# The merge gates of a hybrid encoder block as seven half-size products

## The chip, the cores and the metric

The kernel runs on one Trainium2 chip, on 8 cores, as one program launch. Each core computes 1024 tokens of the output: four sequences of 2048 tokens, each split over two cores. The cores exchange nothing. The metric is the device time of the slowest core in microseconds (us); lower is better.

## The reference, cut to what matters

Each token passes a mixer with two branches, an output projection, a SwiGLU layer and a gated embedding. The change touches the mixer's merge, with `D_MODEL` = 2048 and `MIX_A` = `MIX_B` = 1024:

```python
h = rms_norm(x, g_pre_mix[i])
proj = h @ w_in[i]                                       # (B, S, IN_COLS)
(a_x, a_b, a_c, q, k, v, og, a_lr, gate_a, gate_b) = jnp.split(proj, split_idx, axis=-1)
y_a = short_conv_branch(a_x, a_b, a_c, conv_w[i], w_a_out[i])          # (B, S, D)
y_b = gla_branch(q, k, v, og, a_lr, w_alpha_up[i], b_alpha_up[i], gla_head_gain[i], w_b_out[i])
mix = jax.nn.sigmoid(gate_a) * y_a + jax.nn.sigmoid(gate_b) * y_b
x = x + rms_norm(mix @ w_mix_out[i], g_post_mix[i])
```

`gate_a` and `gate_b` are two projections of h (2048 values in) to 2048 columns each. Each branch ends in a projection from 1024 to 2048 (`@ w_out`).

## The kernel before

The kernel is written engine by engine, with semaphore flags between them, so each engine's order is the order in which its function (`tensor`, `scalar`, `vector`, `sync`, `pool`) is written. TensorE runs through these stages: norms and prefix state (from 0 us), attention (to about 377 us), short convolution (to about 507), the merge stage with the gates (to about 839), output projection and norms (to about 1019), the SwiGLU hidden layer (to about 1502), its down projection, and the embedding gate.

**Convolution.** The words X, C, B of `WORDS2` stand for three groups of 16 matmuls each (`128x512`, contraction 2048 in 16 steps of 128). n = 0 to 15 counts 8 channel groups times two halves of 512 tokens; B15 is the last group of the stage. VectorE evicts B n into `ua` at L1196 (flag `v_ua`). All read `hT`, the normed input, transposed.

**Merge stage, before.** For each of 16 column chunks `dc` and each half of the tokens there are four groups: `ga` and `gb` (16 matmuls each, on `hT`), `ya` (8, on `ua`) and `yb` (8, on `ubT`). ScalarE turns `ga`, `gb` into sigmoids (L830), VectorE multiplies them with `ya`, `yb` (L1203) and adds the two (L1205) into `mixT`. GpSimd (POOL) issues one weight load of 1.5 MB per chunk (L1540; sizes as they land, bf16) into a ring of three slots; a load waits until the last reader of what lay there is done.

**Hidden layer.** Its gate and up projections (from chunk 4 on) already work as the change will: `seven(n)` takes a 256-column block of weights and all 1024 tokens, cuts both in 2 x 2 blocks, and computes the block product from seven products of 8 matmuls each (56 instead of 64). The order on TensorE is M4, M5, M1, M2, M3, M7, M6. VectorE prepares five weight sums per n (L1267) into seven slots and, once for the stage, five sums of activations (L1272; two of them are written over blocks of the activations themselves). ScalarE copies M4, M5, M1 out of PSUM (L888). POOL combines the copies (L1592, L1595), VectorE forms the rest (L1329, L1331, L1333, L1340), and ScalarE or VectorE uses the four result blocks. M2 adds into the bank of M4, M3 into that of M5, M7 into that of M1, so each waits for the copy (`a_product`) of its bank. Here POOL also issues the loads of 1 MB, three products ahead.

PSUM has 8 banks; `fill` takes the next one in turn and waits until its last content was read.

Of the kernel before, what the change touches and what calls it, by code (L numbers as in the profile page):

```python
# [8 lines left out]
BF16 = mybir.dt.bfloat16  # L9
# [11 lines left out]
RING = 36864  # L21
# [37 lines left out]

PAIRS = 40  # L60
WSUMS = ["M5", "M1", "M2", "M7", "M6"]
# [47 lines left out]
def ring_plan():  # L109
# [3 lines left out]
    sizes += [(("gate", c), 12288) for c in range(16)]  # L113
# [6 lines left out]
    for n, (name, size) in enumerate(sizes):  # L120
        if at + size > RING or name in (("mix", 1), ("ffu", 0), ("fd", 0, 0)):
            at = 0
        if name[0] == "ffs":
# [12 lines left out]
def one_pass(counts):  # L136
# [15 lines left out]
    w_gate = din("w_gate", [16, 128, 6144])  # L152
# [89 lines left out]
    sga = [at(38144 + 2048 * j, 2048) for j in range(2)]  # L242
    sgc = [at(60160 + 2048 * j, 2048) for j in range(2)]
# [104 lines left out]
    def tensor(pe):  # L348
# [172 lines left out]


        for dc in range(16):
            wt = k3(weights(("gate", dc)), 48)
            wa, wga, wbo, wgb = wt[:, 0:8, :], wt[:, 8:24, :], wt[:, 24:32, :], wt[:, 32:48, :]
            w.wait_ge(*loaded(("gate", dc)))
            for half in range(2):
                n, ts = dc * 2 + half, halves(half)
                bk = fill(every, ("ga", n), sig, "a", n)
                group(bk[:, :], [(wga[:, k, :], hT[:, k, ts]) for k in range(16)], "ga", n)  # L530
                bk = fill(every, ("gb", n), sig, "b", n)
                group(bk[:, :], [(wgb[:, k, :], hT[:, k, ts]) for k in range(16)], "gb", n)
# [6 lines left out]
                group(bk[:, :], [(wbo[:, k, :], ubT[:, k, ts]) for k in range(8)], "yb", n)  # L539
# [45 lines left out]
        def product(n, name, out, lhs, rhs, start):  # L585
            group(out[:, :], [(lhs[:, k, :], rhs[:, k, :]) for k in range(8)], n, name, start=start, stop=True, again=not start)

        def seven(n):

            (a11, _), (_, a22) = weight_blocks(n)  # L590
            (b11, b12), (b21, b22) = half_blocks()
            ws = [wslot[(5 * n + m) % 7] for m in range(5)]
            bk = fill(every, (n, "b"), comb, n, "r2")
            w.wait_ge(*loaded(("ffs", n)))
            w.wait_ge(hsum, "21-11")
            product(n, "M4", bk, a22, b21, True)
            bk = fill(every, (n, "c"), comb, n, "r1")
            w.wait_ge(wsum, n, 0)
            product(n, "M5", bk, ws[0], b22, True)
            bk = fill(every, (n, "a"), comb, n, "C11")  # L600
            w.wait_ge(wsum, n, 1)
            product(n, "M1", bk, ws[1], hsA, True)
            w.wait_ge(prod, n, "M4")
            w.wait_ge(wsum, n, 2)
            product(n, "M2", bank(n, "b"), ws[2], b11, False)
            w.wait_ge(prod, n, "M5")
            w.wait_ge(hsum, "12-22")
            product(n, "M3", bank(n, "c"), a11, b12, False)
            w.wait_ge(prod, n, "M1")
            w.wait_ge(wsum, n, 3)  # L610
            product(n, "M7", bank(n, "a"), ws[3], hsB, False)
            bk = fill(every, (n, "d"), comb, n, "C22")
            w.wait_ge(wsum, n, 4)
            product(n, "M6", bk, ws[4], hsC, True)

        for n in range(PAIRS):
            seven(n)
# [59 lines left out]
    def scalar(a):  # L677
# [147 lines left out]
        for n in range(32):  # L825
            for which, src, out in (("a", "ga", sga[n % 2]), ("b", "gb", sgc[n % 2])):
                w.wait_ge(mm, src, n)
                if n >= 2:
                    w.wait_ge(mixe, n - 2)
                a.activation(out=out, in_=bank(src, n)[:, :], func=AF.Sigmoid).then_inc(sig.sem, sig.up(which, n))  # L830
# [877 lines left out]
```

## Time and profile before

| | us |
|---|---|
| median of 3 runs | 1979.87 (1979.6 to 2014.97) |
| the profiled execution, its own time | 1975.82 |
| its span, slowest core (others from 1965.3) | 1974.3 |
| PE busy | 1913.0 (97%) |
| DVE (VectorE) busy | 824.1 (42%) |
| ACT (ScalarE) busy | 549.5 (28%) |
| POOL (GpSimd) busy | 259.3 (13%) |

The profile shows the slowest core. The span runs from its first to its last instruction; the time is 1.5 us longer. PE is TensorE's matmuls, SP issues plain loads and stores. A time in brackets behind a row is how long the engine had been idle ahead of it, and behind the arrow what released it. Durations overlap from row to row, since a row's end is that of its results.

### The profile page before, as it was taken

The page shows a single profiled execution, that of the slowest core. Times are in us where ns is not written, and L with a number is a line of the kernel's source. Part 1 is how long each engine was busy: PE and PEld are TensorE (multiplying, and loading weights), DVE is VectorE, ACT ScalarE, POOL GpSimd, SP SyncE. Part 2 cuts the span into 40 slices and gives each one's busy share as a digit, 9 for nine tenths or more (in the row PEclk, how much of TensorE's full clock was granted, in tenths as well). Part 3 has the DMA queues.
Part 4 walks back from the last instruction along what each step waited for, and adds up shares of the span by engine and source line. Part 5 has one row for each costly group of instructions (what it writes and reads, how often), then busy time and mean ns, then how long its engine had stood idle before and what let it go on. Part 6 is the DMA issues. An engine that isn't in the chain of part 4 may idle for free.

```text
span 1974.3 us, 26777 instructions; the slowest of 8 cores (1965.3 to 1974.3 us)
## 1 busy us (share of the span) xinstructions
PE 1913.0 (97%) x9744; PEld 908.5 (46%) x9744; DVE 824.1 (42%) x1275; ACT 549.5 (28%) x1110; POOL 259.3 (13%) x265
## 2 busy tenths in 40 slices
PE   5999999999999999999999999999999999998896
PEld 3644555544444444444444444444444444444442
DVE  5746666433221122124655556656552101006416
ACT  4744554200111111114712222222221001005645
POOL 0011111000000000000012213223221000000233
PEclk9999999999999999999999999999999999999998
DMA  9830324645645475366755546536546554567264
GB/s 252 222 53 1 47 41 62 100 65 86 117 64 89 72 116 88 58 113 147 216 88 87 93 70 113 86 65 107 88 84 108 90 87 73 86 128 168 41 97 171
DMA packets 49804, 194.27 MB, mean 98 GB/s; under 512 B 3307, under 2 KB 4715, under 8 KB 43660
## 3 DMA queue, kind: packets, MB, share of 16 engines
q0 software_dynamic: 38688, 137.44, 44.2%
q1 hardware_dynamic: 10988, 55.13, 8.7%
q8 instruction: 81, 1.33, 0.3%
q14 instruction: 47, 0.39, 0.1%
HBM read 313.20 MB, written 16.78 MB: 167 GB/s over the span
## 4 chain that ended last, share of the span: by engine, by line
PE 93%; DMA 4%; DVE 1%; issue 1%; ACT 1%; DVEq 0%; POOL 0%; SPq 0%; ACTq 0%; POOLq 0%
PE bank L365 91%; DMA arena<-w_ple 2%; PE bank L371 1%; DMA arena<-w_k 1%; DMA arena<-w_fd 1%; DVE arena L1029 1%; DMA arena<-xp 0%; DVE arena L1389 0%; DVEq L1625 0%; ACT arena L985 0%; ACT arena L850 0%; ACT arena L971 0%; PE bank L445 0%; ACT arena L969 0%; PE bank L446 0%
## 5 line engine op out<-in xcount | busy, mean ns | idle before, releaser
L365 PE MATMUL bank<-arena 128*128 128x512 bf16 (+3 forms) x9024 | 1879.8, 369 | 23.1 <-DVE arena L1029 11.3
L365 PEld LDWEIGHTS bank<-arena 128*128 128x128 bf16 (+1 forms) x9024 | 862.2, 98 | 1007.5 <-issue 48.3
L1267 DVE TENSOR_TENSOR arena<-arena 128x1024 bf16<-128x1024 bf16 x200 | 140.1, 722 | 53.0 <-PE bank L365 41.7
L1203 DVE TENSOR_TENSOR arena<-bank,arena 128x512 f32<-128x512 f32 x64 | 44.3, 692 | 263.7 <-PE bank L365 263.7
L836 ACT ACTIVATE arena<-bank 128x512 bf16<-128x512 f32 x64 | 38.1, 595 | 342.9 <-DVE arena L1351 267.2
L888 ACT ACTIVATE arena<-bank 128x512 f32<-128x512 f32 x120 | 71.6, 596 | 209.4 <-PE bank L365 202.6
L1351 DVE TENSOR_TENSOR arena<-bank,arena 128x512 f32<-128x512 f32 x32 | 22.0, 690 | 251.6 <-PE bank L365 251.6
L830 ACT ACTIVATE arena<-bank 128x512 f32<-128x512 f32 x64 | 38.2, 597 | 285.7 <-PE bank L365 285.7
L1029 DVE TENSOR_TENSOR arena<-bank,arena 128x1024 bf16<-128x1024 bf16 x64 | 74.9, 1216 | 18.9 <-PE bank L371 18.9
L1592 POOL TENSOR_TENSOR arena<-arena 128x512 f32<-128x512 f32 x40 | 50.8, 1270 | 231.3 <-ACT arena L888 231.2
L371 PE MATMUL bank<-arena 128*128 128x128 bf16 x656 | 50.4, 226 | 20.5 <-DVE arena L1057 18.0
L1540 POOL DMA_DIRECT2D arena<-w_ffu x44 | 32.2, 733 | 242.2 <-PE bank L365 176.4
L371 PEld LDWEIGHTS bank<-arena 128*128 128x128 bf16 x656 | 43.7, 101 | 34.0 <-issue 24.3
L1616 POOL TENSOR_TENSOR arena<-arena 128x512 f32<-128x512 f32 x31 | 46.4, 1502 | 90.7 <-DVE arena L1379 75.9
L1379 DVE TENSOR_TENSOR arena<-bank,arena 128x512 f32<-128x512 f32 x32 | 22.1, 689 | 83.5 <-ACT arena L973 58.3
L1329 DVE TENSOR_TENSOR arena<-bank,arena 128x512 f32<-128x512 f32 x40 | 27.5, 687 | 66.2 <-ACT arena L896 52.4
L1540 POOL DMA_DIRECT2D arena<-w_gate x16 | 12.3, 770 | 322.0 <-PE bank L365 322.0
L1595 POOL TENSOR_TENSOR arena<-arena 128x512 f32<-128x512 f32 x40 | 51.6, 1291 | 19.5 <-ACT arena L888 18.6
L1302 DVE TENSOR_TENSOR arena<-bank,arena 128x512 bf16<-128x512 f32 x40 | 27.6, 691 | 60.4 <-PE bank L365 60.4
L1243 DVE TENSOR_TENSOR arena<-bank,arena 128x512 f32<-128x512 f32 x32 | 22.1, 691 | 67.4 <-PE bank L365 67.4
L1567 POOL TENSOR_TENSOR arena<-arena 128x256 f32<-128x256 f32 x32 | 23.8, 767 | 158.9 <-DVE arena L1128 158.9
L1540 POOL DMA_DIRECT2D arena<-w_fd x16 | 11.9, 746 | 243.7 <-PE bank L365 224.2
(117 smaller groups left out, 967.7 us busy)
## 6 DMA issues: line engine op xcount, KB each, us to landing
arena<-w_ffu POOLq DMA_DIRECT2D x44, 1024.0 KB, 10.1
arena<-w_gate POOLq DMA_DIRECT2D x16, 1536.0 KB, 13.0
arena<-w_fd POOLq DMA_DIRECT2D x16, 1408.0 KB, 13.0
arena<-x SPq DMA_DIRECT2D x16, 1024.0 KB, 10.3
arena<-w_conv POOLq DMA_DIRECT2D x8, 1536.0 KB, 12.9
arena<-xp SPq DMA_DIRECT2D x8, 1024.0 KB, 14.6
arena<-w_mix POOLq DMA_DIRECT2D x4, 2048.0 KB, 17.8
x1s<-arena SPq DMA_DIRECT2D x8, 1024.0 KB, 6.7
```

The costliest lines, as they stand in the source:

```text
L365: ins = pe.matmul(out, lhsT=l, rhs=r, start=(start and j == 0), stop=(stop and j == len(pairs) - 1), skip_group_check=again)
L371: ins = pe.transpose(out=out[:, j * 128:(j + 1) * 128], in_=a, identity=ident)
L830: a.activation(out=out, in_=bank(src, n)[:, :], func=AF.Sigmoid).then_inc(sig.sem, sig.up(which, n))
L836: a.activation(out=jk, in_=bk, func=AF.Square, accum_out=ssqp[:, i, cbk:cbk + 1]).then_inc(fl.sem, fl.up(*key))
L888: a.activation(out=out, in_=bank(n, key)[:, :], func=AF.Copy).then_inc(prod.sem, prod.up(n, name))
L1029: v.tensor_tensor(out=out[:, half * 8:(half + 1) * 8, :], in0=bk[:, :].bitcast(BF16).rearrange("p (k t) -> p k t", k=8), in1=gcol[:, gi, h ...
L1203: v.tensor_tensor(out=g, in0=bank(src, n)[:, :], in1=g, op=ALU.mult).then_inc(gmul.sem, gmul.up(which, n))
L1267: v.tensor_tensor(out=wslot[at_ % 7], in0=x, in1=y, op=op).then_inc(wsum.sem, wsum.up(n, m))
L1540: g.dma_start(out=at(RING_LO + lo, hi - lo, BF16), in_=src, max_dma_last_dim=8192).then_inc(fl.sem, fl.up(n, by=16))
L1592: g.tensor_tensor(out=P4[n % 2], in0=P4[n % 2], in1=P5, op=ALU.subtract).then_inc(pdif.sem, pdif.up(n, "t"))
L1595: g.tensor_tensor(out=P1, in0=P1, in1=P4[n % 2], op=ALU.add).then_inc(pdif.sem, pdif.up(n, "q"))
L1616: g.tensor_tensor(out=out, in0=src, in1=gbs[s], op=ALU.mult).then_inc(egain.sem, egain.up(m))
```

## The change

- The gate projections are taken in pairs of chunks: `seven` now serves both stages, described by a `Stage` (`gates`, `up`). A pair `gp` (8 of them) is `seven` for gate A (n = 2gp), `seven` for gate B (n = 2gp + 1), then four times `ya`, `yb` of 8 matmuls each, as before.
- Weights come in three loads of 1 MB per pair (`ga`, `gb`, `y`), in three fixed places of the ring; the six slots for weight sums take the ring's last 12 KB per partition.
- ScalarE copies three products per n and takes four sigmoids. POOL forms two sums per n, between the loads. VectorE forms five weight sums and four combinations per n; the five sums of activations stand behind the evictions of B11 to B15.
- Each of the four result blocks has its own tile for the sigmoid. On SP the four gain loads and the residual tile 0 wait for the last M6, and residual tile 1 for the end of the stage, where before the first five were issued at its start. The first `w_mix` load is issued behind pair 4's loads, before it was issued behind chunk 11.

The core of the diff (the rest renames keys so that both stages share the helpers):

```diff
-    sizes += [(("gate", c), 12288) for c in range(16)]
+    sizes += [((kind, c), 8192) for c in range(8) for kind in ("ga", "gb", "y")]
...
+    in_ring = [RING_LO + 24576 + 2048 * j for j in range(6)]
+    gates = stage("g", hT, (60160, 62208, 64256, 66304), in_ring, 0, (75008, 177408, 185600))
...
-        for dc in range(16):
-            wt = k3(weights(("gate", dc)), 48)
-            wa, wga, wbo, wgb = wt[:, 0:8, :], wt[:, 8:24, :], wt[:, 24:32, :], wt[:, 32:48, :]
-            w.wait_ge(*loaded(("gate", dc)))
-            for half in range(2):
-                n, ts = dc * 2 + half, halves(half)
-                bk = fill(every, ("ga", n), sig, "a", n)
-                group(bk[:, :], [(wga[:, k, :], hT[:, k, ts]) for k in range(16)], "ga", n)
-                bk = fill(every, ("gb", n), sig, "b", n)
-                group(bk[:, :], [(wgb[:, k, :], hT[:, k, ts]) for k in range(16)], "gb", n)
+        for gp in range(8):
+            seven(gates, 2 * gp)
+            seven(gates, 2 * gp + 1)
+            wt = weights(("y", gp)).rearrange("p (y c k m) -> p y c k m", y=2, c=2, k=8)
+            w.wait_ge(*loaded(("y", gp)))
+            for j in range(4):
+                n, ts = gp * 4 + j, halves(j % 2)
                 bk = fill(every, ("ya", n), gmul, "a", n)
                 w.wait_ge(uav, 15)
-                group(bk[:, :], [(wa[:, k, :], ua[:, k, ts]) for k in range(8)], "ya", n)
+                group(bk[:, :], [(wt[:, 0, j // 2, k, :], ua[:, k, ts]) for k in range(8)], "ya", n)
...
+        for n in range(16):
+            if n >= 2:
+                w.wait_ge(comb, "g", n - 2, "C11")
+            copy_out(gates, n, "M4", "b", gates.p4[n % 2])
+            if n % 2 == 1:
+                w.wait_ge(comb, "g", n - 1, "C22")
+                merge_gate(n - 1, "22", gates.p1)
+            if n >= 1:
+                w.wait_ge(sig, n - 1, "11")
+            copy_out(gates, n, "M5", "c", gates.p5)
+            if n >= 1:
+                w.wait_ge(sig, n - 1, "22")
+            copy_out(gates, n, "M1", "a", gates.p1)
+            w.wait_ge(mm, "g", n, "M2")
+            merge_gate(n, "21", bank("g", n, "b")[:, :])
+            w.wait_ge(mm, "g", n, "M3")
+            merge_gate(n, "12", bank("g", n, "c")[:, :])
+            w.wait_ge(comb, "g", n, "C11")
+            merge_gate(n, "11", gates.p5)
+            if n % 2 == 1:
+                w.wait_ge(comb, "g", n, "C22")
+                merge_gate(n, "22", gates.p1)
...
+                if n in (11, 12, 13):
+                    half_sum(gates, {11: "11+22", 12: "21+22", 13: "11+12"}[n])
+                elif n == 14:
+                    w.wait_ge(hsum, "g", "21+22")
+                    half_sum(gates, "21-11")
+                    for m in range(5):
+                        weight_sum(gates, 0, m)
...
+        w.wait_ge(mm, "B", 15)
+        w.wait_ge(hsum, "g", "11+12")
+        half_sum(gates, "12-22")
+        for gp in range(8):
+            for n in (2 * gp, 2 * gp + 1):
+                if n % 2 == 0:
+                    for m in range(3):
+                        weight_sum(gates, n + 1, m)
+                w.wait_ge(mm, "g", n, "M3")
+                w.wait_ge(sig, n, "12")
+                rest(gates, n)
+                if n % 2 == 0:
+                    weight_sum(gates, n + 1, 3)
+                block_11(gates, n)
+                if n % 2 == 0:
+                    weight_sum(gates, n + 1, 4)
+                block_22(gates, n)
...
+                if gp < 7:
+                    for m in ((0,), (1,), (2,), (3, 4))[j]:
+                        weight_sum(gates, 2 * gp + 2, m)
...
+        for j, kind in enumerate(("ga", "gb", "y")):
+            load((kind, 0), w_gate[j])
+        for c in range(8):
+            for j, kind in enumerate(("ga", "gb", "y")):
+                if j < 2:
+                    product_sums(gates, 2 * c + j)
+                if c < 7:
+                    load((kind, c + 1), w_gate[3 * c + 3 + j])
+            if c == 4:
                 w.wait_ge(uav, 15)
                 load(("mix", 0), w_mix[0])
```

A load waits for the last reader of its place. So `ga` 0 waits for B13, `gb` 0 and `y` 0 for B15 (parts of conv 7 lay there); later `ga` and `gb` wait for M3 of the product that they replace and its fifth weight sum, `y` for the pair's last `yb`.

On TensorE, at the start of the merge stage, there stood before (from the last 15 matmuls of B15; then `ga`, `gb`, `ya`, `yb` of half 0 and `ga`, `gb` of half 1):

```order
600 L365 MATMUL bank0<-arena 128x512 x15
601 L365 MATMUL bank0<-arena 128x512 [waits ld_w0,v_ua]
602 L365 MATMUL bank0<-arena 128x512 x15
603 L365 MATMUL bank1<-arena 128x512 [waits a_ux]
604 L365 MATMUL bank1<-arena 128x512 x15
605 L365 MATMUL bank2<-arena 128x512 [waits v_u]
606 L365 MATMUL bank2<-arena 128x512 x7
607 L365 MATMUL bank3<-arena 128x512 [waits v_u_edge]
608 L365 MATMUL bank3<-arena 128x512 x7
609 L365 MATMUL bank4<-arena 128x512 [waits v_u_edge]
610 L365 MATMUL bank4<-arena 128x512 x15
```

and now (M4, M5, M1, M2 and M3 of n = 0, then, from row 615, M4 and M5 of n = 1):

```order
601 L383 MATMUL bank0<-arena 128x512 [waits v_ua,ld_w0,v_half_sum]
602 L383 MATMUL bank0<-arena 128x512 x7
603 L383 MATMUL bank1<-arena 128x512 [waits a_ux,v_weight_sum]
604 L383 MATMUL bank1<-arena 128x512 x7
605 L383 MATMUL bank2<-arena 128x512 [waits v_u,v_weight_sum]
...
607 L383 MATMUL bank0<-arena 128x512 [waits a_product,v_weight_sum]
608 L383 MATMUL bank0<-arena 128x512 x7
609 L383 MATMUL bank1<-arena 128x512 [waits a_product,v_half_sum]
...
615 L383 MATMUL bank4<-arena 128x512 [waits v_u_edge,ld_w1]
616 L383 MATMUL bank4<-arena 128x512 x7
617 L383 MATMUL bank5<-arena 128x512 [waits v_u_edge,v_weight_sum]
```

The first group of the stage still waits for VectorE's last eviction of the convolution (`v_ua`); groups of 16 have become groups of 8, which wait for VectorE's sums and for ScalarE's copies, and the second load (`ld_w1`) is needed seven groups in.

On VectorE, around the end of the convolution, there stood before (eviction of B14, then n = 15 and the first merge multiplications):

```order
450 L1196 TENSOR_TENSOR arena<-bank,arena 128x512 [waits mm_groups,v_conv_y]
451 L1178 COPY arena<-arena 128x2
452 L1181 TENSOR_TENSOR arena<-bank,arena 128x512 [waits mm_groups,a_ux]
453 L1190 TENSOR_SCALAR arena<-arena 128x512 [waits v_u_edge,v_u,v_ua]
454 L1193 SCALAR_TENSOR_TENSOR arena<-arena 128x512 [waits v_conv_y] x2
455 L1196 TENSOR_TENSOR arena<-bank,arena 128x512 [waits mm_groups,v_conv_y]
456 L1203 TENSOR_TENSOR arena<-bank,arena 128x512 [waits mm_groups,a_sigmoid] x2
457 L1205 TENSOR_TENSOR arena<-arena 128x512 [waits v_gate_mul]
```

and now (L1146 is a sum of activations, L1141 a weight sum, L1253 the eviction that was L1196, L1265 and L1267 combine products):

```order
453 L1253 TENSOR_TENSOR arena<-bank,arena 128x512 [waits mm_groups,v_conv_y]
454 L1146 TENSOR_TENSOR arena<-arena 128x8x512 [waits v_half_sum]
455 L1141 TENSOR_TENSOR arena<-arena 128x1024 [waits ld_w0]
456 L1141 TENSOR_TENSOR arena<-arena 128x1024 x4
457 L1235 COPY arena<-arena 128x2
458 L1238 TENSOR_TENSOR arena<-bank,arena 128x512 [waits mm_groups,a_ux]
...
461 L1253 TENSOR_TENSOR arena<-bank,arena 128x512 [waits mm_groups,v_conv_y]
462 L1146 TENSOR_TENSOR arena<-arena 128x8x512 [waits v_half_sum]
463 L1141 TENSOR_TENSOR arena<-arena 128x1024 [waits ld_w1]
464 L1141 TENSOR_TENSOR arena<-arena 128x1024 [waits mm_groups,v_weight_sum] x2
465 L1265 TENSOR_TENSOR arena<-bank,arena 128x512 [waits mm_groups,a_sigmoid,g_product_sum]
466 L1267 TENSOR_TENSOR arena<-arena,bank 128x512 [waits v_product_sum]
```

Six sums now stand between the eviction of B14 and the work on C15, one more behind the eviction of B15, and then a weight sum that waits for the load of `gb` 0 stands ahead of the combination of n = 0.

## Rows read from the trace of the kernel before

**Rows 1.** The page's part 4: shares of the last-ending chain by engine.

```profile
PE 93%; DMA 4%; DVE 1%; issue 1%; ACT 1%; DVEq 0%; POOL 0%; SPq 0%; ACTq 0%; POOLq 0%
```

**Rows 2.** The chain in order of time: start us, us, what.

```profile
507.47 421.47 PE bank L365 x1952
...
1115.45 24.17 PE bank L365 x112
1139.74 24.17 PE bank L365 x112
...
1285.45 464.49 PE bank L365 x2152
```

**Rows 3.** Waits of PE, 507.5 to 960 us: us in total, times, longest.

```profile
PE bank L365 <- DVE arena L1029: 2.3, 1, 2.3
PE bank L365 <- DVE arena L1196: 1.0, 1, 1.0
```

**Rows 4.** Timeline, end of convolution: start us, us, what [idle before <-releaser].

```profile
485.49 0.78 POOL L1540 DMA_DIRECT2D arena<-w_gate  x1 [20.75 <-PE bank L365]
...
496.28 0.69 DVE L1196 TENSOR_TENSOR arena<-bank,arena 128x512 bf16<-128x512 f32 x1 [0.39 <-PE bank L365]
496.88 0.16 DVE L1178 COPY arena<-arena 128x2 f32<-128x2 f32 x1
...
503.18 0.69 DVE L1181 TENSOR_TENSOR arena<-bank,arena 128x512 f32<-128x512 f32 x1 [6.14 <-PE bank L365]
...
506.63 0.69 DVE L1196 TENSOR_TENSOR arena<-bank,arena 128x512 bf16<-128x512 f32 x1 [0.39 <-PE bank L365]
507.01 0.77 POOL L1540 DMA_DIRECT2D arena<-w_gate  x1 [20.75 <-PE bank L365]
```

**Rows 5.** Timeline, VectorE's activation and weight sums ahead of the hidden layer.

```profile
1005.62 4.68 DVE L1272 TENSOR_TENSOR arena<-arena 128x4096 bf16<-128x4096 bf16 x2
...
1014.73 1.89 DVE L1267 TENSOR_TENSOR arena<-arena 128x1024 bf16<-128x1024 bf16 x3
```

**Rows 6.** Timeline, `seven` n = 2 of the hidden layer and the first copy of n = 3.

```profile
1044.64 0.60 ACT L888 ACTIVATE arena<-bank 128x512 f32<-128x512 f32 x1 [8.04 <-PE bank L365]
...
1047.12 1.26 POOL L1592 TENSOR_TENSOR arena<-arena 128x512 f32<-128x512 f32 x1 [6.40 <-ACT arena L888]
...
1052.32 0.69 DVE L1329 TENSOR_TENSOR arena<-bank,arena 128x512 f32<-128x512 f32 x1 [3.39 <-ACT arena L896]
...
1056.73 0.60 ACT L888 ACTIVATE arena<-bank 128x512 f32<-128x512 f32 x1 [1.60 <-PE bank L365]
```

**Rows 7.** POOL's product sums, all 40 of each: ns min/median/max.

```profile
L1592 POOL TENSOR_TENSOR arena<-arena x40: 1253/1256/1697, 1022.9 to 1495.2; 128x512 f32<-128x512 f32 x40
...
L1595 POOL TENSOR_TENSOR arena<-arena x40: 1261/1264/1772, 1024.8 to 1497.0; 128x512 f32<-128x512 f32 x40
```

**Rows 8.** The two `w_ffu` loads issued back to back at 894.9 and 895.6.

```profile
L1540 POOL DMA_DIRECT2D arena<-w_ffu x2: 696/708/721, 894.9 to 895.6; - x2
...
DMA to landing us min/median/max: 9.4/12.4/15.5
```

**Rows 9.** The 16 `w_gate` loads: from issue to landing.

```profile
DMA to landing us min/median/max: 12.3/13.0/16.8
```

**Rows 10.** Two late hand-overs inside the hidden layer, from the timeline.

```profile
1185.35 0.74 POOL L1540 DMA_DIRECT2D arena<-w_ffu  x1 [8.65 <-DVE arena L1267]
...
1353.80 1.90 DVE L1267 TENSOR_TENSOR arena<-arena 128x1024 bf16<-128x1024 bf16 x3 [3.92 <-DMA arena<-w_ffu]
```

**Rows 11.** Windows: busy us of PE, PEld, DVE, ACT, POOL, then granted clock, DMA share, GB/s.

```profile
507.50:839.50 332.00, 332.00 (x1539) 150.54 (x1540) 65.22 (x95) 39.49 (x65) 11.84 (x16) 1.00 0.55 89
...
955.00:960.00 5.00, 4.46 (x14) 1.73 (x15) 3.39 (x4) 1.69 (x3) 0.00 (x0) 0.66 1.02 225
...
1020.00:1500.00 480.00, 480.00 (x2237) 217.99 (x2236) 288.17 (x440) 121.24 (x208) 130.34 (x118) 1.00 0.52 87
```

**Rows 12.** Waits of PE over the whole span, on the embedding's weight loads.

```profile
PE bank L365 <- DMA arena<-w_ple: 5.7, 2, 4.7
```

More of the change, by code:

```diff
@@ L1 @@
 import numpy as np
+from collections import namedtuple
 from contextlib import ExitStack
@@ L520, in tensor, with product @@
                     group(bk[:, :], [(wb[:, k, :], hT[:, k, halves(half)]) for k in range(16)], "B", n)
-        for dc in range(16):
-            wt = k3(weights(("gate", dc)), 48)
-            wa, wga, wbo, wgb = wt[:, 0:8, :], wt[:, 8:24, :], wt[:, 24:32, :], wt[:, 32:48, :]
-            w.wait_ge(*loaded(("gate", dc)))
-            for half in range(2):
-                n, ts = dc * 2 + half, halves(half)
-                bk = fill(every, ("ga", n), sig, "a", n)
-                group(bk[:, :], [(wga[:, k, :], hT[:, k, ts]) for k in range(16)], "ga", n)
-                bk = fill(every, ("gb", n), sig, "b", n)
-                group(bk[:, :], [(wgb[:, k, :], hT[:, k, ts]) for k in range(16)], "gb", n)
+        def product(st, n, name, out, lhs, rhs, start):
+            group(out[:, :], [(lhs[:, k, :], rhs[:, k, :]) for k in range(8)], st.tag, n, name, start=start, stop=True, again=not start)
@@ new lines, in seven @@
+        def seven(st, n):
+            t = st.tag
+            (a11, _), (_, a22) = weight_blocks(st, n)
+            (b11, _), (_, b22) = st.blocks
+            ws = [slot_of(st, n, m) for m in range(5)]
+            bk = fill(every, (t, n, "b"), comb, t, n, "r2")
+            w.wait_ge(*loaded(load_of(st, n)))
+            w.wait_ge(hsum, t, "21-11")
+            product(st, n, "M4", bk, a22, st.hs["21-11"], True)
+            bk = fill(every, (t, n, "c"), comb, t, n, "r1")
+            w.wait_ge(wsum, t, n, 0)
+            product(st, n, "M5", bk, ws[0], b22, True)
+            bk = fill(every, (t, n, "a"), comb, t, n, "C11")
+            w.wait_ge(wsum, t, n, 1)
+            product(st, n, "M1", bk, ws[1], st.hs["11+22"], True)
+            w.wait_ge(prod, t, n, "M4")
+            w.wait_ge(wsum, t, n, 2)
+            product(st, n, "M2", bank(t, n, "b"), ws[2], b11, False)
+            w.wait_ge(prod, t, n, "M5")
+            w.wait_ge(hsum, t, "12-22")
+            product(st, n, "M3", bank(t, n, "c"), a11, st.hs["12-22"], False)
+            w.wait_ge(prod, t, n, "M1")
+            w.wait_ge(wsum, t, n, 3)
+            product(st, n, "M7", bank(t, n, "a"), ws[3], st.hs["21+22"], False)
+            bk = fill(every, (t, n, "d"), comb, t, n, "C22")
+            w.wait_ge(wsum, t, n, 4)
+            product(st, n, "M6", bk, ws[4], st.hs["11+12"], True)
@@ L538, in tensor @@
                     w.wait_ge(ubTe, t)
-                group(bk[:, :], [(wbo[:, k, :], ubT[:, k, ts]) for k in range(8)], "yb", n)
+                group(bk[:, :], [(wt[:, 1, j // 2, k, :], ubT[:, k, ts]) for k in range(8)], "yb", n)
         def post_flip(stage, turn, i, xn_s):
@@ L584, in tensor @@
             ff_up(fc, 1)
[L585 to L614, printed above, removed]
         for n in range(PAIRS):
-            seven(n)
+            seven(up, n)
             if n % 2 == 1 and 3 <= n // 2 < 11:
@@ L1458, in sync @@
         residual(2)
+        w.wait_ge(mixe, 31)
+        residual(1)
         for j in range(8):
@@ L1578, in pool, with product_sums @@
                 load(("conv", n // 2), w_conv[n // 2])
-        for c in range(16):
-            load(("gate", c), w_gate[c])
-            if c == 11:
+        def product_sums(st, n):
+            p4 = st.p4[n % 2]
+            w.wait_ge(prod, st.tag, n, "M5")
+            g.tensor_tensor(out=p4, in0=p4, in1=st.p5, op=ALU.subtract).then_inc(pdif.sem, pdif.up(st.tag, n, "t"))
+            w.wait_ge(prod, st.tag, n, "M1")
+            w.wait_ge(pdif, st.tag, n, "t")
+            g.tensor_tensor(out=st.p1, in0=st.p1, in1=p4, op=ALU.add).then_inc(pdif.sem, pdif.up(st.tag, n, "q"))
+        for j, kind in enumerate(("ga", "gb", "y")):
[7 more added lines that the diff above has]
+            if c == 4:
                 w.wait_ge(uav, 15)
```

214 lines of the change are left out of this document (113 added, 101 removed).

## Prediction

> **What bounds the kernel now.** I read the chain that ended last first: 93% of the span is TensorE [rows 1]. Then the chain in order of time around the merge stage: one unbroken piece of TensorE work begins with the stage at 507.47 and runs 421 us, over all of the stage's 1536 matmuls and 416 more [rows 2]. TensorE's waits agree: between 507.5 and 960 us it waits for others twice, 3.3 us together, and only 1.0 of it (for VectorE's eviction of B15) concerns this stage, at its first group [rows 3]. In the windows the other engines are mostly idle there: VectorE is busy 65 of 332 us, ScalarE 39, POOL 12, at granted clock 1.00 [rows 11]. So a matmul less in this stage is its own duration less in the span, as long as the new work of the others stays under TensorE's.
>
> **What is removed.** For two chunks the stage had four units (chunk, half) of 16 + 16 + 8 + 8 = 48 matmuls, 192. Now it has 2 x 7 x 8 = 112 for the gates and 64 for `ya`, `yb`, 176. Over 8 pairs 128 matmuls go, all `128x512`. Their price comes from the hidden layer, which already runs `seven`: a pair of them is 112 matmuls in 24.17 us, 0.2158 us each; the piece with the merge stage gives 421.47 / 1952 = 0.2159 [rows 2]. So small groups cost no more than groups of 16, and 128 x 0.2158 = **27.6 us** go from TensorE.
>
> **What is added, engine by engine.** The hidden layer is the nearest row for all of it. Its 480 us hold 40 `seven`s, with VectorE busy 288, ScalarE 121, POOL 130, and TensorE without a wait [rows 11]; the piece of 464 us is unbroken [rows 2]. The new stage holds 16 `seven`s in 332 - 27.6 = 304 us, so less than half the density. VectorE: 65 us as before plus 80 weight sums of about 0.6 (three took 1.89), five activation sums of 2.3 to 2.4 (two took 4.68) and 64 combinations of 0.69 [rows 5, 6]: 65 + 48 + 12 + 44 = 169 us. ScalarE: 39 + 48 copies of 0.60 = 68 us. POOL: 12 + 32 sums of 1.26 + 8 more loads of about 0.7 = 58 us [rows 6, 7, 8]. No engine becomes the bound; what matters is latency, at three places.
>
> *The entry.* VectorE now has an activation sum and five weight sums between the evictions of B14 and B15. The eviction frees it at 496.88 (where the small copy begins); 2.3 to 2.4 for the sum and 5 x 0.6 plus a tail of 0.1 for the others end at 502.4, the small copy at 502.5; the work on C15 starts at 503.18 [rows 4, 5]. Free by 0.6 us, and what would be late next is the eviction of B15 and with it the first product. The load of `ga` 0 goes out where `w_gate` did, at 485.49, and lands 9.4 (1 MB) to 13.0 (the median for 1.5 MB) later: at most 498.5, before VectorE wants it (499.3) [rows 4, 8, 9]. The three earlier activation sums, behind B11 to B13, lie in idle time of 6 us per n [rows 4]. So the first product starts at 507.47 as before, with the same wait of 1.0. The sum "12-22", behind the eviction of B15 (about 507.3), ends by 509.8; M3 wants it at 507.47 + 4 x 1.73 = 514.4.
>
> *The second load.* `gb` 0 must wait for B15: issued at 507.01 like the third `w_gate` before, now with `y` 0 right behind and no SP loads beside it. Two such loads back to back landed 9.4 and 15.5 us after issue [rows 8]. So `gb` 0 is there at 516.4 (I take this row, as it is the same pair of issues) and `y` 0 at 523.3, wanted at 507.47 + 24.2 = 531.7. M4 of n = 1 wants `gb` 0 at 507.47 + 7 x 1.73 = 519.6, 3.2 us later, and M5, 1.7 us further on, the weight sum that VectorE makes 0.7 after landing. VectorE stands at that weight sum from 509.8 on, with the combination of n = 0 queued behind it; ScalarE's copy of n = 1's M4 is behind that. From the landing it takes 1.9 (three weight sums) + 1.4 + 0.6 + 0.7 to C11, 0.6 + 0.6 on ScalarE: 5.9 us, 522.3, and M2 of n = 1 wants it at 524.8. Reserve 2.5 us. Cost taken: 0; upper bound: the slowest `w_gate` landing, 16.8 [rows 9], below as a rival.
>
> *The steady pair.* Counting from the pair's first matmul T: in the hidden layer n = 2 begins at 1042.8 (its first copy at 1044.64, less 0.1 and 1.73). POOL's first sum starts 4.3 later, VectorE's first combination 9.5 later, held by ScalarE's use of block 12, and the copy of the next n's M4 begins 13.9 later and ends at 14.5 [rows 6]. TensorE's M2 of the next n wants that copy at T + 10 x 1.726 = T + 17.3: **reserve 2.8 us**. The merge stage has the same orders and durations there, a sigmoid for a silu. Between B's `seven` and the next A's lie 13.8 us of `ya`, `yb`, in which VectorE needs at most 3 x 0.69 + 2 x 0.6 = 3.3 us per 3.45. The loads: `ga` is issued at T + 8.6, wanted by VectorE at T + 27.7; `gb` at T + 20.7, wanted at T + 38; `y` at T + 38, wanted at T + 62. Each has at least 17 us, 1 MB takes about 10. The 2 MB of `w_mix`, put between the loads of pairs 5 and 6, adds about 12 (6.1 us per further MB [rows 8]) to one `ga`, which then arrives about when VectorE wants it, and 9 us before TensorE does.
>
> The exit is as it was: the last `yb` and its multiplication end the stage, and the first 2 MB of `w_mix` are long there. SP's gains and residual tile 0 start at the last M6, 17 us before the first eviction that wants a gain; eight free banks give 27 us more. Residual tile 1 starts at the end of the stage, 69 us (20 groups of 3.45) before its use.
>
> **The sum.** Span 1974.3 - 27.6 = 1946.7 us. Its own time 1975.82 lies 1.5 above the span: 1948.2. That execution was 4.05 us under the median of the runs shown, 1979.87; the forecast for the median is 1979.87 - 27.6 = **1952 us** (1952.3).
>
> **The rivals.**
>
> *The second load is late (0.10).* For: it was the slowest of 16 (16.8) that was issued at just this place [rows 9]. Against: it had 1.5 MB, and SP's loads beside it. At 16.8 it lands at 523.8: TensorE waits 4.2, then 0.8 for the copy behind it, and the clock may drop as in the slice 955 to 960, behind a wait of 2.3 us: granted clock 0.66 over 5 us [rows 3, 11], the lower of its two levels for part of it, 1.7 us of work lost. Together 6.7: 1959 us.
>
> *Every pair waits for a copy: slower than before (0.01).* Block 12, POOL's sum, VectorE's combination, C11, ScalarE's copy of M4 is one chain; past 2.8 us of lateness TensorE waits once per pair, and from 2.8 + 27.6 / 8 = 6.3 us on the kernel is slower than before. At 7.3 us it loses 8 x 4.5 = 36 us: 1988 us. For: POOL's sums vary, up to 1.70 and 1.77 instead of 1.26 [rows 7], and in the hidden layer POOL once stood 8.65 us at a load, VectorE 3.92 us at a late weight [rows 10]. Against: both lie inside pieces without any wait of TensorE [rows 2], and the merge stage has twice the distance between such chains.
>
> The Trainium skill (SBUF — State Buffer, Who interferes with whom) says that a VectorE instruction with two SBUF inputs contends with a GpSimd instruction that reads SBUF, and that one blocks the other for its whole length. By that rule both of POOL's sums could each wait for a weight sum of 0.6, 1.2 us per `seven`. Slowest rows against medians, 0.44 and 0.51 us more [rows 7], are within it; either way it is less than the reserve, so that this rule alone costs nothing.
>
> *A little of this per pair (0.05):* up to 1 us of waits each, 8 us in all: 1953 to 1960.
>
> *The gain is lost later (0.04).* The embedding's weight loads already hold TensorE 5.7 us [rows 12]; if they did not move with it, they would take back as much again: 1958. Against: each load waits for a slot that TensorE frees, so they move along.
>
> **Chances.** All gain kept: 0.80, at 1952, own range 1948 to 1956 for the 4 us by which single executions differ. A gain over 2% (39.6 us) would need 12 us beyond the removed matmuls and has no row that offers it: 0.01. Slower by over 2% needs 67 us of new waits: 0.01. So within 2%, which is about what a measurement of this kernel can tell from no change, 0.98. The range reaches to the late load and the small waits: 1946 to 1960.
>
> **What would show it.** Per pair the chain should advance by 176 x 0.2158 = 38.0 us; the last gate eviction should come near 812. TensorE's wait at the first group should stay 1.0; no wait for `v_weight_sum`, `a_product` or `w_gate`; the landing of the second load under 12.5. A first wait above 1.0 would convict the six sums at the entry; a wait of equal size in each pair, ScalarE's copies. If the stage shrinks by 27.6 and the span does not, the later stages took it back.

## The result, and the profile after

| | before | after |
|---|---|---|
| median, us | 1979.73 | 1952.61 |
| the profiled execution, its own time | 1975.82 | 1951.39 |
| its span, slowest core | 1974.3 | 1949.9 |
| DVE / ACT / POOL busy | 824.1 / 549.5 / 259.3 | 922.8 / 578.1 / 304.9 |

The ratio is 0.9864, with a 95% interval of 0.9851 to 0.9878: 27 us faster, clear of the interval, but within the 2% that counts as the same. Some executions of every kernel showed a lower granted clock on one die and took longer, five of *again* and *again2* by only 20 us (1970 instead of 1950; with them these runs' ratios to the kernel before are 0.9925 and 0.9897, without them both are 0.986), and each time below is the median of the others. The forecast was 1952 us, with bounds of 1946 and 1960.

The page after, part 1 (busy us, share of the span, instructions):

```profile
PE 1886.4 (97%) x9616; PEld 896.6 (46%) x9616; DVE 922.8 (47%) x1424; ACT 578.1 (30%) x1158; POOL 304.9 (16%) x305
```

128 matmuls fewer; VectorE has 99 us more work, ScalarE 29, POOL 46 (the estimates: 104, 29, 46). The chain in order of time, of the kernel after (its slowest core began the stage 2.3 us later than the core of [rows 2]):

```profile
508.69 0.70 DVE arena L1253
509.39 0.35 issue
509.74 393.84 PE bank L383 x1824
903.58 0.89 PE bank L389 x16
```

This answers to the piece of 421.47 us in [rows 2]: again unbroken from the stage's first matmul into the norms, now with 1824 = 1952 - 128 matmuls, at the same 0.2159 us each. 421.47 - 393.84 = **27.63 us**. And TensorE's waits, 480 to 960 us, answer to [rows 3]:

```profile
PE bank L383 <- DVE arena L1068: 2.3, 1, 2.3
PE bank L383 <- DVE arena L1253: 1.2, 1, 1.2
```

Nothing in it comes from a weight sum, a copy or a load, on any of the 8 cores. The first wait (L1253) grew from 1.0 to 1.2 or 1.3 on all 8 cores. The entry, as a timeline, answers to [rows 4]:

```profile
498.32 0.69 DVE L1253 TENSOR_TENSOR arena<-bank,arena 128x512 bf16<-128x512 f32 x1 [0.39 <-PE bank L383]
498.93 2.28 DVE L1146 TENSOR_TENSOR arena<-arena 128x4096 bf16<-128x4096 bf16 x1
501.13 3.09 DVE L1141 TENSOR_TENSOR arena<-arena 128x1024 bf16<-128x1024 bf16 x5
501.75 0.60 ACT L834 ACTIVATE arena<-bank 128x512 f32<-128x512 f32 x1 [10.21 <-PE bank L383]
504.14 0.16 DVE L1235 COPY arena<-arena 128x2 f32<-128x2 f32 x1
505.23 0.69 DVE L1238 TENSOR_TENSOR arena<-bank,arena 128x512 f32<-128x512 f32 x1 [0.93 <-PE bank L383]
...
509.06 1.43 POOL L1619 DMA_DIRECT2D arena<-w_gate  x2 [20.79 <-PE bank L383]
...
519.91 1.90 DVE L1141 TENSOR_TENSOR arena<-arena 128x1024 bf16<-128x1024 bf16 x3 [8.34 <-DMA arena<-w_gate]
```

There are two margins to see here. VectorE, with its six sums between B14 and C15, still stood idle 0.93 us ahead of C15. And it waited 8.34 us for the second load, `gb` 0, which landed 10.8 us behind its issue, at 519.9. M4 of n = 1 wanted it at 509.74 + 12.09 = 521.8: 1.9 us to spare. This is the slowest core; over the 8 cores of this execution the same load landed 8.3 to 11.0 us behind its issue, 9.9 on the mean. The last multiplication of the stage began at 814.0, which is the forecast 812 and the 2.3 us of the later start.

To leave the noise of one core's start aside, the table below counts from the start of the last eviction of the convolution, as the mean over the 8 cores of each profile: to the first eviction of the output projection, and to the end. The first column is the merge stage's length plus a constant.

| kernel | stage, us | to the end, us |
|---|---|---|
| before | 336.2 | 1464.3 |
| after | 308.8 | 1438.6 |
| again | 308.8 | 1436.7 |
| again2 | 308.8 | 1436.9 |
| eight | 336.4 | 1465.6 |
| direct | 336.2 | 1464.5 |
| banks | 307.5 | 1437.1 |
| banks2 | 307.7 | 1437.0 |
| y_first | 314.0 | 1442.7 |
| late8 | 335.5 | 1464.9 |

So the stage lost 27.4 us (27.6 less the 0.2 of the first wait), and the kernels ended 25.7 to 27.6 us earlier. The three profiles of the changed kernel agree to 0.1 us in the first column and differ by 1.9 us in the second, so a difference of 1 us can be read from the first column only.

### The profile page after: what moved, and what is told of

It is laid out like the page before. It is cut to its first block, busy times and chain, and to the rows that moved or that the text cites. A ratio compares the mean times of both kernels' runs of the same rounds, so it can differ in the third digit from the quotient of the medians.

```text
span 1949.9 us, 27185 instructions; the slowest of 8 cores (1943.3 to 1949.9 us)
## 1 busy us (share of the span) xinstructions
PE 1886.4 (97%) x9616; PEld 896.6 (46%) x9616; DVE 922.8 (47%) x1424; ACT 578.1 (30%) x1158; POOL 304.9 (16%) x305
## 4 chain that ended last, share of the span: by engine, by line
PE 91%; DMA 5%; DVE 1%; issue 1%; ACT 1%; DVEq 0%; SPq 0%; ACTq 0%; POOLq 0%
PE bank L383 90%; DMA arena<-xp 2%; DMA arena<-x 1%; PE bank L389 1%; DMA arena<-w_ple 1%; DMA arena<-w_fd 1%; DVE arena L1068 1%; ACT arena L738 0%; DVE arena L1466 0%; DVE arena L1096 0%; DVE arena L1109 0%; DVEq L1716 0%; ACT arena L893 0%; DVE arena L1323 0%; ACT arena L1010 0%
## 5 line engine op out<-in xcount | busy, mean ns | idle before, releaser
L383 PE MATMUL bank<-arena 128*128 128x512 bf16 (+2 forms) x8896 | 1853.1, 369 | 24.9 <-DVE arena L1068 11.9
L383 PEld LDWEIGHTS bank<-arena 128*128 128x128 bf16 (+1 forms) x8896 | 850.3, 98 | 994.7 <-issue 51.2
L1141 DVE TENSOR_TENSOR arena<-arena 128x1024 bf16<-128x1024 bf16 x280 | 191.7, 706 | 71.9 <-PE bank L383 48.9
L1428 DVE TENSOR_TENSOR arena<-bank,arena 128x512 f32<-128x512 f32 x32 | 22.1, 691 | 251.9 <-PE bank L383 251.7
L1663 POOL TENSOR_TENSOR arena<-arena 128x512 f32<-128x512 f32 x56 | 71.9, 1285 | 310.1 <-ACT arena L843 310.0
L1265 DVE TENSOR_TENSOR arena<-bank,arena 128x512 f32<-128x512 f32 x56 | 38.5, 687 | 155.1 <-ACT arena L849 87.0
L1666 POOL TENSOR_TENSOR arena<-arena 128x512 f32<-128x512 f32 x56 | 71.3, 1274 | 26.7 <-ACT arena L843 25.2
L1456 DVE TENSOR_TENSOR arena<-bank,arena 128x512 f32<-128x512 f32 x32 | 22.0, 689 | 85.7 <-ACT arena L1012 61.5
L1707 POOL TENSOR_TENSOR arena<-arena 128x512 f32<-128x512 f32 x31 | 46.3, 1499 | 92.2 <-DVE arena L1456 77.4
L1301 DVE TENSOR_TENSOR arena<-bank,arena 128x512 f32<-128x512 f32 x64 | 43.9, 688 | 35.0 <-PE bank L383 35.0
L1385 DVE TENSOR_TENSOR arena<-bank,arena 128x512 bf16<-128x512 f32 x40 | 27.6, 690 | 59.7 <-PE bank L383 59.7
L1344 DVE TENSOR_TENSOR arena<-bank,arena 128x512 f32<-128x512 f32 x32 | 22.1, 690 | 67.4 <-PE bank L383 67.4
L1619 POOL DMA_DIRECT2D arena<-w_gate x24 | 17.5, 728 | 204.5 <-PE bank L383 204.5
## 6 DMA issues: line engine op xcount, KB each, us to landing
arena<-w_conv POOLq DMA_DIRECT2D x8, 1536.0 KB, 13.9
```

The lines of the kernel that those rows point to most:

```text
L383: ins = pe.matmul(out, lhsT=l, rhs=r, start=(start and j == 0), stop=(stop and j == len(pairs) - 1), skip_group_check=again)
L1141: v.tensor_tensor(out=slot_of(st, n, m), in0=x, in1=y, op=op).then_inc(wsum.sem, wsum.up(st.tag, n, m))
L1265: v.tensor_tensor(out=st.p1, in0=bank(st.tag, n, "c")[:, :], in1=st.p1, op=ALU.add).then_inc(comb.sem, comb.up(st.tag, n, "r1"))
L1301: v.tensor_tensor(out=g, in0=bank(src, n)[:, :], in1=g, op=ALU.mult).then_inc(gmul.sem, gmul.up(which, n))
L1619: g.dma_start(out=at(RING_LO + lo, hi - lo, BF16), in_=src, max_dma_last_dim=8192).then_inc(fl.sem, fl.up(n, by=16))
L1663: g.tensor_tensor(out=p4, in0=p4, in1=st.p5, op=ALU.subtract).then_inc(pdif.sem, pdif.up(st.tag, n, "t"))
```

## The experiments

**Is it the product count alone?** *eight* computes M4 of each gate twice (16 times 8 more matmuls, the 128 that were removed) and keeps all the rest:

```diff
             w.wait_ge(hsum, t, "21-11")
+            if t == "g":
+                for k in range(8):
+                    pe.matmul(bk[:, :], lhsT=a22[:, k, :], rhs=st.hs["21-11"][:, k, :], start=(k == 0), stop=(k == 7))
             product(st, n, "M4", bk, a22, st.hs["21-11"], True)
```

> The changed kernel, with each merge-gate M4 computed twice into the same bank (the second overwrites the first): 8 products of 8 matmuls instead of 7, so the stage has its 1536 matmuls back, while all the side work of the seven products (weight sums, copies, product sums, three loads of 1 MB) stays. Theory (the gain is the 128 removed matmuls and nothing else, the side work costs nothing): 128 x 0.2158 = 27.6 us more than the changed kernel, 1980 us, ratio to before 1.000 within 0.001. Rival (the side work or the loads cost time, and the product count gave more than 27.6): above 1983. Rival (part of the gain came from the new grouping or loads): below 1977.

*direct* keeps the pairs and the three loads, and computes each block directly (the sums, copies and product sums of the gates are gone; VectorE, ScalarE and POOL lose their parts):

```diff
-            seven(gates, 2 * gp)
-            seven(gates, 2 * gp + 1)
+            direct(2 * gp)
+            direct(2 * gp + 1)
...
+        def direct(n):
+            wt = weights(load_of(gates, n)).rearrange("p (c k m) -> p c k m", c=2, k=16)
+            w.wait_ge(*loaded(load_of(gates, n)))
+            for c in BLOCKS:
+                bk = fill(every, ("g", n, c), sig, n, c)
+                group(bk[:, :], [(wt[:, int(c[0]) - 1, k, :], hT[:, k, halves(int(c[1]) - 1)]) for k in range(16)], "g", n, c)
```

> The changed kernel with its pairs, its three loads of 1 MB and its order of stages, but each gate block computed directly from 16 matmuls (4 blocks, 64 matmuls), with no sums, copies or product sums. Theory (grouping and loads are worth nothing by themselves): 1980 us, ratio to before 1.000 within 0.001. Rival (three loads of 1 MB instead of two of 1.5 MB, or fewer switches of operand, gain or lose): more than 3 us away from 1980. Against the run eight it tells what the side work costs: by the theory 0 to 1 us.

Measured: *eight* 1978.0 us, ratio 1.0003 (0.9993 to 1.0013); *direct* 1976.2, ratio 0.9989 (0.9970 to 1.0009); the kernel before on that chip 1977.1 and the changed one 1950.2. One lies 0.8 us above the kernel before, the other 0.9 below it, and neither can be told from it. The chain of *direct*, in order of time:

```profile
508.12 421.47 PE bank L383 x1952
```

It is the piece of [rows 2] to the hundredth. The chain of *eight* (L554 is the doubled M4):

```profile
509.08 1.89 PE bank L554 x8
510.97 12.09 PE bank L383 x56
523.05 1.73 PE bank L554 x8
524.78 25.90 PE bank L383 x120
550.68 1.73 PE bank L554 x8
552.40 12.09 PE bank L383 x56
```

A pair takes 550.68 - 509.08 = 41.6, or 41.4 between later pairs, the old pair's 192 matmuls. So the grouping and the loads are worth nothing by themselves, and the side work costs the first wait's 0.2 us in the stage (336.4 against 336.2). The gain is the matmul count; *eight* takes all of it back: it is 27.8 us slower than the changed kernel. Both were expected at 1980 us, the level of the first measurement, where the kernel before read 1979.7; relative to the kernel before, the expectation of *eight* held and *direct*, at 0.9989, missed its 0.001 by 0.0001 (its rival, more than 3 us away from 1980, is met only by that level). One part of the expectation failed: *eight* and *direct* should lie 0 to 1 us apart and lie 1.7 apart. Only 0.2 of it is in the stage; where the rest arises is open, so over the whole kernel these runs bound the price of the side work at 1.7 us and don't show it to be nothing.

**Is the first wait the bank?** *banks* starts the stage at PSUM bank 3, which has been free for long:

```diff
+        for _ in range(3):
+            every.next()
         for gp in range(8):
             seven(gates, 2 * gp)
...
+        for _ in range(5):
+            every.next()
```

> The changed kernel with the merge stage beginning at PSUM bank 3 instead of bank 0 (three turns skipped ahead of the stage, five behind it). Bank 0 holds B15, so the first product waits for its eviction: 1.2 us in the changed kernel. Bank 3 was free long before. Theory (that wait is the bank alone, and the first product's other inputs are ready: the sum 21-11 and the load ga 0 by 504 us): TensorE goes from B15 straight into M4, 1.2 us less, 1951.4 us, and no new wait for gb 0, whose landing (10.8 us behind its issue) has 2.0 us of reserve, now 0.8. Rival (the reserve at gb 0 is used up, or VectorE's sum 12-22 comes late): the 1.2 us come back as a wait at M4 of n = 1 or at M3 of n = 0, time as in the run again.

> The changed kernel once more, as the yardstick for the run banks: 1952 to 1953 us, ratio to before 0.986 to 0.987.

> The kernel of the run banks again, with more rounds, because its yardstick was disturbed. In the trace of banks the first wait is gone on all 8 cores. Theory: 1.2 us less than the changed kernel, 1949.0 beside 1950.2. Rival (the time is set by which core began late, and a stall of 1.2 us that all cores share is partly given back behind it, in the waits for the loads of the later stages): 0 to 0.6 less.

> The changed kernel beside banks2 on the same chip: 1950 to 1952.5 us, 0.9865 of the kernel before.

In both traces the first wait is gone on all 8 cores, so it was the bank alone. In *banks* no other took its place in the stage. In *banks2* one did, on core 1, where `gb` 0 landed 12.2 us behind its issue; TensorE's waits in the stage there:

```profile
PE bank L383 <- DMA arena<-w_gate: 0.7, 1, 0.7
PE bank L383 <- ACT arena L848: 0.6, 1, 0.6
```

That is the rival of *banks*, on one core of sixteen: the 1.2 us came back, as a wait for the load and one for the copy behind it (L848), and the stage of this core is as long as that of the changed kernel. On the mean of the cores the stage is 1.1 to 1.3 us shorter (table). But the kernel gained less than the 1.2 us expected: 1949.6 us against 1950.2 on one chip, 1949.0 against 1949.8 on the other (*banks* and *again*, *banks2* and *again2*; medians of 2 to 5 executions, ratios of *banks* and *banks2* to before 0.9859, 0.9846 to 0.9871, and 0.9859, 0.9843 to 0.9875). That is 0.6 and 0.7 us, at or just past the upper edge of the rival of *banks2*; with the two chips thrown together it is 0.3. The executions of one kernel spread by up to 1.2 us here, and the ends in the table are too uneven to decide it, so that neither theory is shown. The expected 1952 to 1953 us of *again* was 2 us too high, as was the level of the kernel before; its ratio held, and *again2* lies 0.2 us under its range. One candidate for what is given back is the next wait, that of 2.3 us in the norms. TensorE's timeline of core 0, first *again2*:

```profile
927.98 7.07 PE L383 MATMUL bank<-arena 128*128 128x512 bf16 x32 [2.31 <-DVE arena L1068]
```

then *banks2*:

```profile
926.65 8.70 PE L383 MATMUL bank<-arena 128*128 128x512 bf16 x32 [2.31 <-DVE arena L1073]
```

The same 32 matmuls behind the same wait take 7.07 us on one core and 8.70 on another, because the granted clock is 1.00 in the one and falls in the other, as in the slice at 0.66 in [rows 11]. Windows of 12 us behind the two such waits of the norms read 0.86 or 0.87 instead of 1.00 in 8 of 16 cases in *banks* and 7 in *banks2*, in 3 in *before*, 4 each in *after* and *again*, 5 each in *again2* and *direct* and 6 in *eight*. Each costs 1.6 us; (7.5 - 4.5) x 1.6 / 8 = 0.6 us on the mean. But the count is 5 in *late4* and 8, 10 and 11 in *y_first*, *late6* and *late8* below, which differ from the changed kernel in the merge stage only, so it can't be said that *banks* caused its 8 and 7; this stays open.

**How much reserve has the chain of a steady pair?** *late4*, *late6* and *late8* put 4, 6 or 8 idle additions into VectorE's part of it, once per pair:

```diff
                 rest(gates, n)
                 if n % 2 == 0:
+                    (a11, a12), _ = weight_blocks(gates, n + 1)
+                    for i in range(8):
+                        w.wait_ge(spare, n, i - 1) if i else None
+                        v.tensor_tensor(out=at(72448, 2048, BF16), in0=a11, in1=a12, op=ALU.add).then_inc(spare.sem, spare.up(n, i))
                     weight_sum(gates, n + 1, 3)
```

> The changed kernel with 4 idle additions on VectorE (each as long as a weight sum, each waiting for the one before, about 0.87 us apart, 3.5 us together; the result is used by nothing) between its combination r2 and the weight sum ahead of C11, for gate A of every pair: the chain to C11, ScalarE's sigmoid of block 11 and its copy of gate B's M4 comes 3.5 us later, 8 times. Theory 1 (the prediction's reserve of 2.8 us, counted from the observed copy of M4 to its use by M2): TensorE waits 0.7 us per pair, 5 to 6 us in all, 1956 to 1958. Theory 2 (the chain has more than that: the copy was waiting for TensorE's M4, not for the chain; C11 stands at T + 12.2 and may come as late as T + 15.9, reserve 3.7): no wait, 1951. Theory 3 (there is no reserve to speak of): 8 x 3.5 = 28 more, 1979.

> As late4, with 6 idle additions, 5.2 us. Theory 1 (reserve 2.8): 2.4 us of waits per pair, 19 in all, 1970. Theory 2 (reserve 3.7): 1.5 per pair, 12 in all, 1963. Theory 3: 42 in all, 1993.

> As late4, with 8 idle additions, 7.0 us. Theory 1 (reserve 2.8): 4.2 us of waits per pair, 33 in all, 1985, slower than the kernel before. Theory 2 (reserve 3.7): 3.3 per pair, 26 in all, 1978, about the kernel before. Theory 3: 56 in all, 2007. In each theory the wait stands at M2 of the second gate of a pair, with the copy of M4 as releaser.

Measured: 1950.2 us (one execution, so without an interval), 1963.1 us (ratio 0.9929, 0.9901 to 0.9958) and 1977.9 us (ratio 1.0004, 0.9992 to 1.0016). TensorE's waits for this copy in the stage, on the slowest core of each, us in total, times, longest; *late4*, then *late6*, then *late8*:

```profile
PE bank L384 <- ACT arena L844: 1.4, 1, 1.4
```

```profile
PE bank L384 <- ACT arena L844: 10.3, 8, 3.2
```

```profile
PE bank L384 <- ACT arena L844: 23.4, 8, 5.3
```

L844 is the copy out of PSUM: the releaser that was named. And the place, in *late8*'s timeline:

```profile
604.23 6.26 DVE L1295 TENSOR_TENSOR arena<-arena 128x1024 bf16<-128x1024 bf16 x8
...
611.01 0.68 DVE L1272 TENSOR_TENSOR arena<-bank,arena 128x512 f32<-128x512 f32 x1
...
611.78 0.63 ACT L850 ACTIVATE arena<-arena 128x512 f32<-128x512 f32 x1 [9.12 <-DVE arena L1272]
...
612.32 0.58 ACT L844 ACTIVATE arena<-bank 128x512 f32<-128x512 f32 x1
...
613.15 27.14 PE L384 MATMUL bank<-arena 128*128 128x512 bf16 x125 [2.55 <-ACT arena L844]
```

C11 (L1272), the sigmoid of block 11 (L850), the copy of M4 (L844), then TensorE: the whole chain in four rows. The additions came 0.77 us apart, not 0.87 (6.2 us for 8). A steady pair's wait of 2.55 us puts the reserve at 6.2 - 2.55 = **3.6 us**; *late6* gives the same, 4.6 - (10.3 - 3.2) / 7 = 3.6, and *late4*, at 3.1, waits in no steady pair, on any core. Theory 2 (3.7) holds, theory 1 (2.8) falls. The first pair can have less: on these slowest cores it waits 1.4, 3.2 and 5.3 us. That goes with `gb` 0. In *late8* the first pair waits 2.6 to 2.8 us, like the others, on the three cores where this load landed within 8.8 us, and 3.7 to 5.3 on the five where it took 9.7 to 11.3; in *late4* it waits on the four cores with 10.6 us or more (1.4 to 1.8) and on none of the other four.

**What does a late second load cost?** *y_first* issues `y` 0 ahead of `gb` 0:

```diff
-        for j, kind in enumerate(("ga", "gb", "y")):
+        for j, kind in ((0, "ga"), (2, "y"), (1, "gb")):
             load((kind, 0), w_gate[j])
```

> The changed kernel with the first loads in the order ga, y, gb instead of ga, gb, y: gb of pair 0 lands behind y. Theory (back to back loads land about 9.8 and 15.9 us behind the first issue; M4 of n = 1 wants gb 12.8 us behind it): TensorE waits about 3 us at M4 of n = 1, then up to 0.8 for the copy behind it, and perhaps 1 to 2 us for a lower clock behind the wait: 4 to 6 us more, 1954 to 1957, all of it in the first pair. Rival (the second load has more reserve than counted): no wait, 1951.

Measured: 1955.3 us (two executions), 5.5 above the changed kernel as measured on two other chips (the kernel before read 1976.9 to 1977.1 on all three). Its timeline, and its windows (columns as in [rows 11]):

```profile
509.15 1.43 POOL L1619 DMA_DIRECT2D arena<-w_gate  x2 [20.79 <-PE bank L383]
...
527.31 1.90 DVE L1141 TENSOR_TENSOR arena<-arena 128x1024 bf16<-128x1024 bf16 x3 [15.65 <-DMA arena<-w_gate]
...
527.35 17.96 PE L383 MATMUL bank<-arena 128*128 128x512 bf16 x74 [5.28 <-DMA arena<-w_gate]
```

```profile
520.00:525.00 5.00, 2.07 (x10) 0.75 (x8) 0.00 (x0) 0.00 (x0) 0.00 (x0) 0.93 0.98 152
525.00:530.00 5.00, 2.65 (x7) 1.00 (x8) 2.58 (x5) 0.00 (x0) 0.00 (x0) 0.50 1.02 197
530.00:535.00 5.00, 5.00 (x22) 2.07 (x21) 3.00 (x5) 2.61 (x5) 0.63 (x1) 0.89 0.12 24
```

On this core the load landed 18.2 us behind the first issue, and TensorE waited 5.28 us. Over the 8 cores it landed after 14.6 to 18.2 us (16.6 on the mean, 15.9 expected), and the waits are 1.8 to 5.3 us, 3.7 on the mean (3 expected). Behind this wait the granted clock was 0.50, the lower of its two levels, for the first matmuls. What follows depends on the clock. On the five cores with waits of 2.9 us and more it fell, and no wait for a copy came, as TensorE reached M2 later. On the three with 1.8, 2.3 and 2.7 us it stayed at 1.00, and the expected wait for the copy came. TensorE's waits there, of core 2:

```profile
PE bank L383 <- DMA arena<-w_gate: 1.8, 1, 1.8
PE bank L383 <- ACT arena L843: 0.6, 1, 0.6
```

The stage is 5.2 us longer on the mean of the cores. So the order of these two loads is worth 5 us, and the margin of `gb` 0 is real but small.

## Why the prediction was right, point by point

- *What is removed*: right. 27.6 us predicted, 27.63 in the chain, 27.4 in the stage's mean, and *eight* gives all of it back.
- *What is added costs nothing*: right in the steady pair; no wait of TensorE, and the new work within 6% of what was worked out. In the stage *direct* and *eight* show it from two sides; over the whole kernel they leave up to 1.7 us open.
- *The entry*: VectorE's reserve ahead of C15 was counted as 0.6 and is 0.93, as the sums took slightly less than the values taken. "With the same wait of 1.0" missed by 0.2, and the sign that was named for it, "a first wait above 1.0 would convict the six sums", misleads. The sums are not the cause: VectorE stood idle ahead of C15, and the eviction of B15 began 3.46 us behind C15 as before (3.45). The 0.2 lies behind the eviction: from its start to TensorE's it is 509.74 - 508.69 = 1.05 us, where it was 507.47 - 506.63 = 0.84. M4 now stands behind three flags instead of two. That the flags are the reason is only argued; the kernels whose first matmul waits for three (*after*, *eight*) have 1.2, those with two (*before*, *direct*) 1.0.
- *The second load*: the mechanism was right, the spread of the landing was left out. 9.4 us was taken from one pair of loads; 8.3 to 11.0 came on the 8 cores, 10.8 on the slowest. There the reserve was 1.9 us instead of 3.2 at M4, and the tighter one, 2.5 at the copy for M2, became 1.2: 519.9 + 5.9 = 525.8 against 509.74 + 17.27 = 527.0. The chain of 5.9 us was sized right: on core 1 of *banks2*, M2 waited until about 5.9 us behind the landing.
- *The steady pair*: the times at T + 9.5 and T + 13.9 came as predicted. In the timeline after, rows of VectorE and ScalarE for gate A in pair 1 (its first copy at 549.71, less 0.1 and 1.73, gives T = 547.9):

```profile
549.71 0.60 ACT L843 ACTIVATE arena<-bank 128x512 f32<-128x512 f32 x1 [14.05 <-PE bank L383]
...
557.38 0.69 DVE L1265 TENSOR_TENSOR arena<-bank,arena 128x512 f32<-128x512 f32 x1 [3.39 <-ACT arena L849]
...
559.39 0.68 DVE L1271 TENSOR_TENSOR arena<-bank,arena 128x512 f32<-128x512 f32 x1
...
560.16 0.63 ACT L849 ACTIVATE arena<-arena 128x512 f32<-128x512 f32 x1 [2.95 <-DVE arena L1271]
...
561.80 0.60 ACT L843 ACTIVATE arena<-bank 128x512 f32<-128x512 f32 x1 [1.00 <-PE bank L383]
```

  The step that failed is "reserve 2.8 us". It is the time from the end of this copy to its use. But the last row says that the copy waited 1.00 us for TensorE's own M4, not for the chain. What the chain can be late by is the 2.8 and that idle time, 3.7 to 3.8, and the runs show 3.6.
- *The sum*: 1952.3 against 1952.6. The profiled execution's own time was forecast as 1948.2 and was 1951.4. Of these 3.2 us, 2.1 lie ahead of the merge stage, where its slowest core began later, 0.2 in the first wait and 1.0 behind the piece of 393.84 us. Only the 0.2 is shown to be the change's. That the sum came within 0.3 us is more than the method gives: the same kernel read 1950.2 and 1949.8 on two other chips, where the kernel before, too, was 2.6 to 2.8 us faster. The difference is 26.9 to 27.2 us on all three, 0.4 to 0.7 under the 27.6 predicted.
- *The rivals*: the late load was priced at 6.7 us for a wait of 4.2; *y_first* had waits of 3.7 on the mean and made the stage 5.2 longer. The "0.8 for the copy behind it" came as 0.6 on three cores, and the clock fell on the other five, so the two terms that were added replaced each other. The mechanism of *every pair waits for a copy* was right in place and releaser. Its deciding point, 6.3 us, fits *late8*, whose 6.2 us cost all of the gain, but partly by chance: it rests on the reserve of 2.8, and from 3.6 the steady pairs alone would need 7.1 us. In *late8* TensorE's waits for the copy come to 22.2 us on the mean of the cores, while the stage is 26.7 longer. Part of the difference is the clock, as behind the first pair's wait on the slowest core (39.97 us for 176 matmuls, 38.15 behind the next one). The gain was not lost later: the ends in the table moved by 25.7 to 27.6 us.
- By the rule of the Trainium skill (SBUF — State Buffer, Who interferes with whom) POOL's sums could wait for VectorE's. POOL's L1663 has min/median/max of 1252/1257/1815 ns over 56 after the change, against 1253/1256/1697 over 40 in [rows 7]: most sums don't show it, and the slowest, 0.56 us over the median, is near the 0.6 of a weight sum. That the rule is the reason for these few isn't shown; they stay far below the reserve of 3.6 us that the late runs measured.

The lowest median measured is that of *banks*, 1949.6 and 1949.0 us on its two chips, 0.6 to 0.7 under the changed kernel beside it and hardly more than what these runs tell apart.

## What to carry to other kernels

Where the chain of one engine is unbroken over a stage, price an edit there by its instruction count times the slope of that piece, and look for the price of the new form in a stage that already runs it. Measure a reserve from the event that can move, not from the one that is seen: an instruction that was itself waiting for the bottleneck engine has more slack than its end shows. Of loads issued back to back, put the one that is wanted first ahead, and check the first use behind a stage's change, where the steady state's margins don't hold yet.

## What was not expected of the hardware

- A wait of 2.3 us of TensorE is followed by the lower clock on some cores and not on others of the same execution (7.07 or 8.70 us for the same 32 matmuls); in the merge stage, waits of 1.8 to 2.7 us on three cores left it at 1.00, one of 2.9 was followed by 0.77 and 0.66 over 3 us each, and one of 5.28 by 0.50.
- A wait of 1.2 us that all cores share, taken away, shortened its stage by 1.1 to 1.3 us on the mean and the kernel by 0.6 to 0.7.
- The same 1 MB load landed 8.3 to 11.0 us behind its issue on the 8 cores of one execution, and 12.2 on one core of another. The second of two issued back to back landed 14.6 to 18.2 us behind the first one's issue.
